# Scatter of a pair of experts moved from the full phase to the half phase of the next pair's second step

**Trace summary.** One profiled execution on the slowest core, in us unless ns is written; L12 is line 12 of the kernel. 1 busy time (PEld: TensorE's weight loads), 2 busy tenths in 40 slices (PEclk: granted clock), 3 DMA queues, 4 the chain that ended last, 5 costly groups with the idle time before them and its releaser, 6 DMA issues.

```text
span 1282.0 us, 16453 instructions
## 1 busy us (share of the span) xinstructions
PE 1249.8 (97%) x6737; PEld 901.1 (70%) x6737; DVE 756.6 (59%) x733; ACT 606.0 (47%) x657; POOL 85.4 (7%) x94
## 2 busy tenths in 40 slices
PE   8999999999999799999999999999999999999997
PEld 6987999998988655666666666656566666566653
DVE  6996444555994654555555555555455556555454
ACT  5465344335463544545553444444454555354443
POOL 2510000000430200000000000000000000000000
PEclk9999999999999799999999999999999999999999
DMA  9623555553500899999999999999999999999993
GB/s 365 219 88 117 186 190 196 174 189 116 182 2 1 337 422 428 427 428 426 427 430 414 422 429 420 426 424 428 405 420 420 429 428 427 407 427 427 427 428 130
DMA packets 36454, 419.46 MB, mean 327 GB/s; under 512 B 5818, under 2 KB 6048, under 8 KB 7200
## 3 DMA queue, kind: packets, MB, share of 16 engines
q1 hardware_dynamic: 36176, 418.41, 79.5%
q10 hardware_dynamic: 208, 0.08, 0.0%
HBM read 417.43 MB, written 1.05 MB: 326 GB/s over the span
## 4 chain that ended last, share of the span: by engine, by line
PE 82%; DVE 7%; DMA 7%; ACT 2%; issue 1%; POOL 0%; SPq 0%; POOLq 0%; ACTq 0%; DVEq 0%
PE bank L1727 20%; PE bank L1747 13%; PE bank L1442 12%; PE bank L1733 10%; PE bank L1752 6%; DMA raw<-in_experts 5%; PE bank L1654 5%; PE bank L1428 4%; PE bank L1523 4%; DVE w_lo L1265 3%; PE bank L1710 2%; ACT w_hi L774 1%; DMA raw_more<-in_experts 1%; PE bank L1762 1%; PE bank L1800 1%
## 5 line engine op out<-in xcount | busy, mean ns | idle before, releaser
L1265 DVE TENSOR_TENSOR w_lo<-raw,w_hi 128x2048 fp32r<-128x2048 f32 x106 | 240.8, 2290 | 117.2 <-ACT w_hi L774 116.7
L774 ACT ACTIVATE w_hi<-raw 128x2048 fp32r<-128x2048 f32 x106 | 200.8, 1913 | 102.4 <-DMA raw<-in_experts 60.5
L1727 PE MATMUL bank<-w_hi,t_hi 128*128 128x512 f32 x448 | 180.8, 404 | 7.2 <-DVE w_lo L1265 7.2
L331 DVE TENSOR_TENSOR w_lo<-raw,w_hi 128x2048 fp32r<-128x2048 f32 x59 | 137.8, 2340 | 76.5 <-ACT w_hi L327 76.5
L1265 DVE TENSOR_TENSOR w_lo<-raw_more,w_hi 128x2048 fp32r<-128x2048 f32 x62 | 141.0, 2290 | 68.9 <-ACT w_hi L774 68.5
L1727 PE MATMUL bank<-w_hi,t_lo 128*128 128x512 f32 x448 | 177.6, 396 | 0.0
L1727 PE MATMUL bank<-w_lo,t_hi 128*128 128x512 f32 x448 | 177.4, 396 | 0.0
L774 ACT ACTIVATE w_hi<-raw_more 128x2048 fp32r<-128x2048 f32 x62 | 117.4, 1912 | 56.4 <-DMA raw_more<-in_experts 33.7
L327 ACT ACTIVATE w_hi<-raw 128x2048 fp32r<-128x2048 f32 x59 | 112.8, 1915 | 40.0 <-PE bank L1654 19.5
L1442 PE MATMUL bank<-t_hi,w_hi 128*128 128x256 f32 x416 | 118.7, 285 | 4.4 <-DVE t_lo L954 4.4
L1747 PE MATMUL bank<-raw,t_half 128*64 128x512 f32 x528 | 120.6, 595 | 0.0
(11 more groups left out here) (278 smaller groups left out, 1933.0 us busy)
## 6 DMA issues: line engine op xcount, KB each, us to landing
raw<-in_experts SPq DMA_DIRECT2D x101, 2048.0 KB, 14.1
raw_more<-in_experts SPq DMA_DIRECT2D x66, 2048.0 KB, 14.1
raw<-in_w_in SPq DMA_DIRECT2D x18, 1024.0 KB, 7.0
raw<-in_ffn_w_gate SPq DMA_DIRECT2D x11, 1024.0 KB, 4.9
raw<-in_ffn_w_up SPq DMA_DIRECT2D x11, 1024.0 KB, 4.9
raw<-in_ffn_w_down SPq DMA_DIRECT2D x11, 1024.0 KB, 4.9
raw<-in_w_out SPq DMA_DIRECT2D x8, 1024.0 KB, 5.0
raw<-in_experts SPq DMA_DIRECT2D x2, 1024.0 KB, 6.1
```

Of the source, the lines that this page charges most:

```text
L331: dve.tensor_tensor(w_lo[:, c % SPLIT, :], raw[:, c % RAW, :], w_hi[:, c % SPLIT, :].bitcast(F32), ALU.subtract).then_inc(lo_done, 1)
L774: act.activation(w_hi[:, c % SPLIT, :], raw_slot(m), ACT.Copy).then_inc(hi_done, 1)
L1265: dve.tensor_tensor(w_lo[:, c % SPLIT, :], raw_slot(AT[FULL, s, block]), w_hi[:, c % SPLIT, :].bitcast(F32), ALU.subtract).then_inc(lo_don ...
L1727: ins = pe.matmul(bank[i][:, :], t, w[b][:, k, i, :], start=(block == 0 and k == 0 and (a, b) == (0, 0)), stop=(block == 3 and k == 1 and ...
```

**Timings so far.**

| what | value |
|---|---|
| time, median of 3 runs | 1284.33 us (1282.05 to 1285.72) |
| the profiled execution's own time | 1283.76 us |
| its span | 1282.0 us |
| TensorE matmul busy | 1249.8 us (97%) |
| VectorE busy | 756.6 us (59%) |
| ScalarE busy | 606.0 us (47%) |
| chain that ended last | PE 82%, DVE 7%, DMA 7%, ACT 2% |
| read from HBM | 417.43 MB |

**Computes.**

```python
def swiglu(h, w_gate, w_up, w_down):
    return (jax.nn.silu(h @ w_gate) * (h @ w_up)) @ w_down

def moe(h, w_router, w_gate, w_up, w_down):          # 8 experts, 1024 -> 3584 -> 1024
    t = h.reshape(B * S, D)
    logits = (t @ w_router).astype(jnp.float32)
    top_vals, top_idx = lax.top_k(logits, TOP_K)      # TOP_K = 2
    weights = jax.nn.softmax(top_vals, axis=-1)
    gates = jnp.sum(jax.nn.one_hot(top_idx, N_EXPERTS) * weights[..., None], axis=1)
    y = jnp.zeros_like(t)
    for e in range(N_EXPERTS):
        y = y + gates[:, e:e + 1] * swiglu(t, w_gate[e], w_up[e], w_down[e])
    return y.reshape(B, S, D)
```

**Patch.** VectorE's updates of x (`add_scattered`) and TensorE's quarters (`scatter`) stand in the half phase of the same step. In the full phase the quarters followed units 3 to 6; now they follow the same units of the half phase. On VectorE the first update stands between the splits of the next step's first two units, the second behind both, and the other two behind that.

```diff
@@ VectorE @@
-                for m, u in enumerate(step_units(s)[2:]):
+                for u in step_units(s)[2:]:
                     expert_lo(*u)
-                    if adds and m:
-                        add_scattered(n - 1, m - 1, 3)
...
                 hid_full(s)
-                if adds:
-                    add_scattered(n - 1, 3, 3)
...
-                for u in step_units(s + 1)[:2]:
+                for m, u in enumerate(step_units(s + 1)[:2]):
                     expert_lo(*u)
+                    if adds:
+                        add_scattered(n - 1, m, 3)
+                if adds:
+                    add_scattered(n - 1, 2, 3)
+                    add_scattered(n - 1, 3, 3)
                 hid_of_half(s)
@@ TensorE, full phase @@
                 for m, u in enumerate(step_units(s)):
-                    if scatters and m > 2:
-                        scatter(n - 1, m - 3)
...
                     times_full(*u)
-                if scatters:
-                    scatter(n - 1, 3)
@@ TensorE, half phase @@
-                for u in step_units(s):
+                for m, u in enumerate(step_units(s)):
+                    if scatters and m > 2:
+                        scatter(n - 1, m - 3)
...
                     times_half(*u)
+                if scatters:
+                    scatter(n - 1, 3)
```

**After the run.** Change in run time: +1.4%.

| | before | changed |
|---|---|---|
| time, median (4 runs each) | 1284.55 us | 1303.13 us (1301.2 to 1304.61) |
| the profiled execution's own time, its span | 1283.76, 1282.0 us | 1301.2, 1299.4 us |
| TensorE busy | 1249.8 us | 1259.1 us |
| mean granted clock, as a share of full | 0.991 | 0.986 |

The ratio of the changed kernel to the one before is 1.0144, with a 95% interval of 1.0133 to 1.0156: 18.6 us slower, where 1285.8 us and no change were forecast.

The account below looks back on a forecast made before the run. TensorE was taken to set the pace. +2.7 us for the first scatter, about +0.5 for the other stalls and at most -1.7 for `act_lo` were summed to +1.5, so 1285.8 us, range 1281.8 to 1291.5.

Parts of the forecast that it names:

- TensorE sets the pace, and the quarters only change places: Second step of a pair: unbroken matmuls on TensorE; four quarters, 4.5 us, leave the full phase and return in the half phase.
- At the first scatter TensorE would wait, before the second quarter, for an update behind a late split: Half phase, first scatter: the first update of x ends near 901.5, TensorE is ready at 898.9, 2.7 us lost.
- This should not repeat in full: Second and third scatter: data should be early as slots come free earlier; about +0.5 us for the rest of the stalls.
- TensorE's waits for `act_lo`: Start of a step with a scatter: waits of 1.7 us in all, in three places, shrink; -1.7 us at most.
- The slower case: Data stay late and all three scatters lose 2.7 us: 1292.4 us; slower by over 0.3% was given 0.27.

**Why the prediction was wrong.**

The main cause of the measured outcome: in its new place the first update of x stands, on VectorE, behind the split of the next step's first unit, whose weights land some 6 to 8 us into the half phase. TensorE can't start the second quarter before that update has emptied the PSUM bank, so it stood idle for 4.1, 2.2 and 1.8 us, 8.1 us in all, and after each wait its granted clock was near half for a while (0.52 over the 7 us behind the first), which cost another 8.0 us. The remaining 1.5 us is the net price of the quarters' new place. With the update put ahead of the split the kernel took 1286.3 us, and with the quarters in different banks, so that TensorE doesn't wait for it, 1285.2 us, against 1303.1 us for the change; the forecast was 1285.8 us.

The steps with a scatter are 17.6 us longer in the profiled executions (the medians differ by 18.6). How they are told apart: the three half phases took 65.83 us in all in the changed kernel and 49.75 us with different banks, where nothing waits, so wait and clock are 16.1 us together; the waits are 4.08 + 2.23 + 1.76 = 8.1 us by the trace; the clock is the rest, 8.0 us (3.2, 3.2 and 1.7). A second run bears this out: with the waits filled with useless products, which took 8.4 us, the three half phases took 58.2 us, 8.4 more than with different banks, and nothing was lost to the clock. With different banks the three steps took 102.56 us against 101.04 before: 1.5 us. That is some 2.4 us for the quarters, less 0.8 us of waits for `act_lo` that were shorter.

Point by point:

- **TensorE sets the pace, and the quarters only change places: right.** In the kernel with different banks the full phases lose 4.98 to 5.63 us each and the half phases gain 5.8. I had put a quarter at 1.12 us. It takes 1.33 in the half phase and the unit behind it 1.87 us in place of 1.72, but in the full phase a quarter had a seam too (at the fourth pair, where no other wait interferes, the four quarters took 4.98 us there and 5.79 in the half phase), so the move costs 0.2 us a quarter.
- **At the first scatter TensorE would wait, before the second quarter, for an update behind a late split: the mechanism was right, the size was not.** I gave 2.7 us (901.5 less 898.9 is 2.6) and it was 4.1. The landing time was read at the third pair's second step, where before the change the weights came 1.7 us after the half phase began; at the first scatter it was 3.0 us (688.51 against 685.50). And the half phase came 5.3 us earlier there, not 4.5. At the third pair, where the numbers had been read, the wait was 2.2 us: TensorE was ready for the second quarter 8.9 us into the half phase, not 8.1, and the update was done after 11.1 us, not 10.7.
- **"This should not repeat in full": wrong, the first failed step.** I gave the other two scatters 0.5 us together and they waited 2.2 and 1.8 us. I had thought that loads which no longer fall back would gain a lead. (The dip to 405 GB/s that I took for the scatter's was in the slice from 897 us on, behind that scatter's last quarter, which ended at 895.) Counted from the start of the step, the weights of the three steps landed after 26.2, 24.7 and 23.8 us before, after 26.0, 23.8 and 23.3 in the changed kernel, and after 26.1, 23.3 and 23.9 with different banks, where nothing stops the loads at the scatter. They came 1.4 us earlier at most. What moved is the half phase, which begins 5.0 to 5.6 us earlier, so in the changed kernel the weights of each scatter landed 5.8 us or more after its half phase began. A load can only start when a slot comes free, and with different banks the loads did fall back a step later, to 378 GB/s from 717 to 728 us; I take that to be why no lead grew, but no run isolates it.
- **The clock: left out, and 8.0 us.** I priced the wait by its length alone. A wait of 2.2 us was followed by 3.2 us of loss. The Trainium skill, TensorE: Matmul & The Clock Gate, Part 1, has TensorE at 1.2 GHz when it has been idle and at 2.4 GHz after sustained work; this trace agrees on the two levels, with a granted clock of 0.52 over the 7 us behind the first wait, and of 1.00 where the wait was filled with products of zeros (1295.1 us in place of 1303.1).
- **TensorE's waits for `act_lo` (which VectorE makes for the full expert) at the start of a step with a scatter would shrink by up to 1.7 us: the total fell, but the reading was wrong and the fall in part luck.** From 560 to 1280 us they fell from 1.7 to 0.5 us. But only two of the three places, 0.6 us at 666.4 and 0.5 us at 875.8, stand in such a step; the third, 0.6 us at 1233.1, is in the last pair's seventh step. And the first stands ahead of the first scatter, so nothing that was moved can act on it: it was 0.25, 0.33 and 0.32 us in the changed kernel, with the update ahead of the split and with different banks, and 1.24 us where the wait was filled. Only the 0.5 us at the third pair stands where I had forecast it and behind a scatter that was moved. It is gone in the changed kernel and in the three made from it; what took it away, no run shows.
- **The slower case was underpriced.** Three waits of 2.7 us, 1292.4 us, was my worst case. The measured waits add up to the same 8.1 us, but by luck, since they were 4.1, 2.2 and 1.8; the clock then doubled the loss.

**What to carry to other kernels.**

When work moves on an engine that takes its instructions in order, ask for each one what stands ahead of it and which wait that one carries; an update that frees a buffer should stand ahead of work that waits for a load, and here this swap alone cut the loss from 18.6 to 2.5 us. Read the lateness of data against the new place of its consumer, at every place where the pattern repeats. And if the engine that waits is TensorE, ask what the wait does to its clock: here waits of 4.1, 2.2 and 1.8 us cost 3.2, 3.2 and 1.7 us more each, 16.1 us in all for 8.1 us of waits. Where the wait can't be avoided, useless matmuls that keep it busy can be worth it.

**What the runs showed of the hardware.**

TensorE's granted clock fell after waits of 4.1, 2.2 and 1.8 us, and not after one of 0.8 us. The loss behind the wait of 4.1 us and that behind the wait of 2.2 us were the same, 3.2 us, so between these two it didn't go by the length of the wait. The wait of 1.8 us cost 1.7 us, and the clock had not yet fallen when TensorE started again: it was 1.00 over the first 0.7 us of matmuls behind the wait and 0.55 over the next 3.8 us. Whether the work ahead of the wait plays a part was not tried.

Products of zeros in bfloat16, put in the place of the waits, kept the clock at 1.00 as real work does: 16 of them took 3.3 us from the first start to the next quarter.
